# A hybrid diffusion layer on one core: squares beside the products and two engines sharing the norm stages

### What is the reference?

```python
def rmsnorm(x, g):
    y = x * lax.rsqrt(jnp.mean(x * x, axis=-1, keepdims=True) + RMS_EPS)
    return y * g

def pre(x, mod, i, g):
    return rmsnorm(x, g) * (1.0 + mod[3 * i + 1]) + mod[3 * i]

def post(x, y, mod, i, g, res_w):
    return x + res_w * mod[3 * i + 2] * rmsnorm(y, g)

# x (latent) and ctx (context), the same weights for both
x = post(x, swiglu(pre(x, mod, 0, g_pre[0]), w1_gate, w1_up, w1_down), mod, 0, g_post[0], 0.5)
# token mixing: pre, one input projection, gated DeltaNet and a 2-D DFT, one output projection w_out
x = post(x, mixer_output(...), mod, 1, g_post[1], 1.0)
x = post(x, swiglu(pre(x, mod, 2, g_pre[2]), w2_gate, w2_up, w2_down), mod, 2, g_post[2], 0.5)
```

### Which lines change?

In the last round of the first network, and in the last round of the second, ACT squares each finished tile of the output while PE still works on the following ones, and the sums over partitions are put between the products of that round. In the output projection ACT squares each pair straight from PSUM, and its sum stands behind the next pair's products. The inverse root becomes exp(-0.5 ln(x/D + eps)), both on ACT behind an explicit load of the table of functions. The gate factor is applied by ACT, the multiplication by the inverse root and the addition of the residual by DVE; in the pre norm DVE multiplies, ACT applies scale and shift and makes the high part, DVE the low part. With 256 tokens two tiles are handled by one instruction, and four work slots stand in place of two. The copy of the residual stream is a DMA; the accumulator of the second network is cleared by GpSimd (POOL). The first products of the next dense stage wait for four tiles at a time. The output is stored in four column blocks.

```diff
-        x2 = sb("x2", [P, KT, SEQ], R_XN + 32768)
+        acc3 = sb("acc3", [P, KT, SEQ], R_ACC + 16384)
...
-        v_buf = tmp("v_buf", [P, 2, TOK])
-        sq_buf = tmp("sq_buf", [P, 2, TOK])
+        wk = tmp("wk", [P, 4, TOK])
...
-            for t in range(2):
-                sp.wait_ge(out_copied, 4 * (t + 1))
-                sp.dma_start(out[0, t * P:(t + 1) * P, :], out_rows[:, t, :]).then_inc(out_sem, 16)
-            sp.wait_ge(out_sem, 32)
+            for q in range(4):
+                sp.wait_ge(out_copied, 2 * (q + 1))
+                sp.dma_start(out[0].rearrange("(t p) n -> p t n", p=P)[:, :, 512 * q:512 * q + 512],
+                             out_rows[:, :, 512 * q:512 * q + 512]).then_inc(out_sem, 16)
+            sp.wait_ge(out_sem, 64)
...
-            pool.wait_ge(units_done, PART_SLOTS + 2 * S_KV.weight)
+            pool.wait_ge(units_done, PART_SLOTS + 2 * S_KV.weight - 8)
             for t in range(4):
                 src = (ctx if t < 2 else x)[0, (t % 2) * P:(t % 2 + 1) * P, :]
                 pool.dma_start(x_again[:, t, :], src).then_inc(x_re, 16)
 
+            for q in range(4):
+                pool.wait_ge(x_ok, 4 * q + 4)
+                pool.dma_start(x1[:, 4 * q:4 * q + 4, :], acc[:, 4 * q:4 * q + 4, CTX:TOK]).then_inc(kept, 16)
...
+            pool.wait_ge(hs["vt_mm"], HEADS * PER["vt_mm"])
+            nc.gpsimd.memset(acc3[:], 0.0).then_inc(acc3_zero, 1)
...
+            def squares(r, n, a):
+
+                if n >= 4:
+                    act.wait_ge(sq_used, n - 3)
+                n0 = SQ_AT[r][0] if n < (SQ_AT[r][1] or 99) else SQ_AT[r][1]
+                nc.scalar.activation(slot_of(n, r), span(a, r, n - n0), ACT.Square).then_inc(sq_ok, 1)
...
+                    if sums is not None and u >= 19 and u % 2:
+                        r, a = sums
+                        j = (u - 19) // 2
+                        if j == 0:
+                            act.wait_ge(h_split, 2 * (G + 1))
+                        last_squares(r, a, G, j)
+                if sums is not None:
+                    last_squares(sums[0], sums[1], G, 3)
+
+            def last_squares(r, a, G, j):
+
+                per = 4 if r == 0 else 2
+                for e in range(per):
+                    n = per * j + e
+                    act.wait_ge(down_added, 1 + 16 * G + (n + 1) * (4 // per))
+                    squares(r, SQ_AT[r][0] + n, a)
...
+            def inv_root(n, N, total):
+
+                act.wait_ge(sq_used, total)
+                if n == 2:
+                    act.wait_ge(const_ok, 2)
+                nc.scalar.preload_act_table_set("natural_log_exp_and_others")
+                nc.scalar.activation(rb[:, 0:N], ps[:, 7, 0:N], ACT.Ln, scale=1.0 / D, bias=eps_b).then_inc(ln_ok, 1)
+                act.wait_ge(ln_ok, n - 1)
+                nc.scalar.activation(rb[:, 0:N], rb[:, 0:N], ACT.Exp, scale=-0.5).then_inc(rb_ok, 1)
+
+            def gate(r, n, a):
+
+                k0, k1 = items(r)[n]
+                for k in range(k0, k1):
+                    for s in range(1 if r else 0, 2):
+                        c0 = 0 if r else s * CTX
+                        nc.scalar.activation(a[:, k, c0:c0 + SEQ], a[:, k, c0:c0 + SEQ], ACT.Copy,
+                                             scale=post_g[:, s, k:k + 1]).then_inc(gated, 1)
+
+            def post(r, N, a):
+
+                inv_root(2 + 2 * r, N, SQ_AT[r][0] + len(items(r)))
+                act.wait_ge(coef_ok, (4, 6, 7)[r])
+                num = len(items(r))
+                for n in range(num + 3):
+                    if n < num:
+                        gate(r, n, a)
+                    if n >= 3:
+                        act.wait_ge(x_ok, X_AT[r] + n - 2)
+                        squares(r, SQ_AT[r][1] + n - 3, a)
+
+            def pre(r, N, dst):
+
+                num = len(items(r))
+                inv_root(3 + 2 * r, N, SQ_AT[r][1] + num)
...
+                def hi(n):
+                    act.wait_ge(v_ok, V_AT[r] + 2 * (n + 1))
+                    nc.scalar.activation(span(dst[:, 0], r, n), slot_of(n, r), ACT.Copy).then_inc(v_hi, 1)
+                for n in range(num):
+                    act.wait_ge(scaled, SC_AT[r] + n + 1)
+                    for h in range(2):
+                        k, s = (n, h) if r == 0 else (2 * n + h, 1)
+                        c0 = SEQ * h
+                        nc.scalar.activation(wk[:, n % 4, c0:c0 + SEQ], wk[:, n % 4, c0:c0 + SEQ], ACT.Identity,
+                                             scale=pre_a[:, s, k:k + 1], bias=modT[:, row, s, k:k + 1]).then_inc(v_ok, 1)
+                    if n:
+                        hi(n - 1)
+                hi(num - 1)
...
+            for n in range(KT // 2):
+                i, pr = n // 2, n % 2
+                for uu in range(4):
+                    u = 4 * pr + uu
+                    split_hi(S_OUT, i, u // 2 + 1, u % 2)
+                act.wait_ge(units_done, PART_SLOTS + 2 * S_OUT.weight + 8 * i + 4 * pr + 4)
+                e = SQ_AT[1][0] + n
+                act.wait_ge(sq_used, e - 3)
+                nc.scalar.activation(slot_of(e, 1), ps[:, 2 * pr:2 * pr + 2, 0:SEQ], ACT.Square).then_inc(sq_ok, 1)
+                nc.scalar.activation(acc2[:, 2 * n:2 * n + 2, :], ps[:, 2 * pr:2 * pr + 2, 0:SEQ], ACT.Copy)\
+                    .then_inc(in_copied, 1)
...
+            def out_copy(q):
+                for t in range(2):
+                    act.wait_ge(out_T, 2 * q + t + 1)
+                    nc.scalar.activation(out_rows[:, t, 512 * q:512 * q + 512], ps[:, 4 * t + q, :], ACT.Copy)\
                         .then_inc(out_copied, 1)
+            for n in range(KT // 2):
+                gate(2, n, acc3)
+                if n >= 3 and n % 2:
+                    out_copy((n - 3) // 2)
+            out_copy(3)
 
 
...
+            coefs(0)
+            ffn_round(S_A2, S_A2.iters - 1, ROUNDS - 1, TOK, h_parts, acc, S_A2.iters + 4, per=2)
...
+            def post(r, a, resid):
+
+                num = len(items(r))
+                dve.wait_ge(rb_ok, 2 + 2 * r)
+
+                def add(n):
...
+                        dve.wait_ge(xT_ok, KT + n + 1)
+                    dve.wait_ge(y_scaled, DONE_AT[r] + n + 1)
+                    src = ps[:, n % 4, :] if resid is None else span(resid, r, n)
+                    nc.vector.tensor_tensor(span(a, r, n), span(a, r, n), src, ALU.add).then_inc(x_ok, 1)
+                for n in range(num):
+                    dve.wait_ge(gated, GATED_AT[r] + 2 * (n + 1))
+                    nc.vector.tensor_tensor(span(a, r, n), span(a, r, n), rb_of(r), ALU.mult).then_inc(y_scaled, 1)
+                    if n:
+                        add(n - 1)
+                add(num - 1)
...
+            def pre(r, a, dst):
+
+                num = len(items(r))
+                dve.wait_ge(rb_ok, 3 + 2 * r)
+
+                def lo(n):
+                    dve.wait_ge(v_hi, VH_AT[r] + n + 1)
+                    nc.vector.tensor_tensor(span(dst[:, 1], r, n), slot_of(n, r),
+                                            span(dst[:, 0], r, n).bitcast(F32), ALU.subtract).then_inc(xn_ok, 1)
+                for n in range(num):
+                    if n >= 4:
+                        dve.wait_ge(xn_ok, XN_AT[r] + n - 3)
+                    nc.vector.tensor_tensor(slot_of(n, r), span(a, r, n), rb_of(r), ALU.mult).then_inc(scaled, 1)
+                    if n >= 2:
+                        lo(n - 2)
+                lo(num - 2)
+                lo(num - 1)
+
+            post(0, acc, None)
+            pre(0, acc, xn)
...
+            dve.wait_ge(kept, 64)
+            post(1, acc2, x1)
+            pre(1, acc2, xn2)
+            dve.wait_ge(acc3_zero, 1)
...
+            def sums(r, n, N):
+
+                n0, n1 = SQ_AT[r][0], SQ_AT[r][1] or 99
+                base = n0 if n < n1 else n1
+                e, num = n - base, len(items(r))
+                pe.wait_ge(sq_ok, n + 1)
+                if r == 0:
+                    last = mm(ps[:, 7, :], ones, wk[:, n % 4, :], e == 0, e == num - 1)
+                else:
+                    mm(ps[:, 7, 0:SEQ], ones, wk[:, n % 4, 0:SEQ], e == 0, False)
+                    last = mm(ps[:, 7, 0:SEQ], ones, wk[:, n % 4, SEQ:2 * SEQ], False, e == num - 1)
+                last.then_inc(sq_used, 1)
...
+                        if follow is not None and j < 2:
+                            pe.wait_ge(xn_ok, follow + 2 * (2 * j + b + 1))
                         wide_unit(seg, i, j0 + j, b, banks, N, a)
                 for j in range(4):
                     for b in range(2):
                         down_unit(seg, i, j0 + 8 + j, j, b, G, N, hp)
+                    if last_of is not None and j:
+                        if j == 1 and row is not None:
+                            pe.wait_ge(mod_copied, row + 7)
+                        per = 4 if last_of == 0 else 2
+                        for e in range(per):
```

(104 more changed lines are left out.)

83 lines of the change are left out of this document (24 added, 59 removed).

### What did one profiled run look like?

The page is one execution under the profiler, slowest core; times in us unless marked ns, Lnnn a source line. Parts: engine busy times, 40 slices in busy tenths (PEclk is TensorE's granted clock), DMA queues, the critical chain, the costliest instruction groups (busy, mean ns, idle before and its releaser), DMA issues. The chain is left out here.

```text
span 3363.0 us, 52856 instructions
## 1 busy us (share of the span) xinstructions
PE 3154.7 (94%) x22198; PEld 2706.2 (80%) x22198; DVE 1814.5 (54%) x2192; ACT 1068.6 (32%) x1330; POOL 11.9 (0%) x17
## 2 busy tenths in 40 slices
PE   6899999999999999999599989999797999999997
PEld 3588878878878787786388977777686999999996
DVE  3345556556555565564654645554346555555554
ACT  3222222222222222213533472222345444444433
POOL 0000000000000000000000000000000000000000
PEclk8999999999999999999799999998798999999998
DMA  9735445445455575665032520000343555555551
GB/s 322 265 107 180 143 151 192 141 144 175 144 169 189 199 277 197 212 234 181 25 101 90 167 82 3 2 2 2 113 150 104 184 179 183 175 175 186 175 182 69
DMA packets 323431, 501.87 MB, mean 149 GB/s; under 512 B 7948, under 2 KB 243988, under 8 KB 307668
## 3 DMA queue, kind: packets, MB, share of 16 engines
q1 hardware_dynamic: 321792, 494.89, 43.8%
q0 software_dynamic: 656, 4.46, 0.3%
q10 hardware_dynamic: 836, 0.33, 0.0%
HBM read 497.55 MB, written 2.10 MB: 149 GB/s over the span
## 5 line engine op out<-in xcount | busy, mean ns | idle before, releaser
L1804 PE MATMUL ps<-xn,parts 128*128 128x256 f32 (+1 forms) x11184 | 1904.7, 333 | 60.7 <-DVE xn L1405 50.3
L1804 PEld LDWEIGHTS ps<-xn,parts 128*128 128x128 f32 x11184 | 1696.0, 191 | 270.7 <-DVE xn L1405 32.3
L1191 DVE TENSOR_TENSOR parts<-raw,parts 128x1024 fp32r<-128x1024 f32 x642 | 769.2, 1222 | 578.3 <-ACT parts L641 577.0
L641 ACT ACTIVATE parts<-raw 128x1024 fp32r<-128x1024 f32 x640 | 664.9, 1055 | 1193.8 <-PE ps L1804 978.2
L1804 PE MATMUL ps<-h_parts,parts 128*128 128x512 f32 (+1 forms) x4224 | 742.2, 337 | 26.7 <-DVE h_f L1247 25.2
L1804 PEld LDWEIGHTS ps<-h_parts,parts 128*128 128x128 f32 x4224 | 648.5, 190 | 120.4 <-issue 36.0
L1268 DVE TENSOR_TENSOR acc<-acc,ps 128x256 f32<-128x256 f32 (+1 forms) x336 | 184.1, 548 | 308.8 <-PE ps L1804 308.6
L1211 DVE SCALAR_TENSOR_TENSOR macc<-raw,cs,macc 128x2048 f32<-128x2048 f32 x150 | 348.2, 2347 | 0.0
L1247 DVE TENSOR_TENSOR h_f<-silu_g,ps 128x512 f32<-128x512 f32 (+1 forms) x42 | 39.6, 942 | 223.1 <-PE ps L1804 223.1
L651 ACT ACTIVATE h_parts<-h_f 128x512 fp32r<-128x512 f32 (+1 forms) x42 | 35.1, 836 | 332.8 <-DVE h_f L1247 332.8
L1804 PE MATMUL ps<-sq_buf,c 128*128 128x256 f32 (+1 forms) x160 | 64.2, 522 | 17.1 <-ACT sq_buf L764 12.3
(11 more groups left out here) (205 smaller groups left out, 1369.5 us busy)
## 6 DMA issues: line engine op xcount, KB each, us to landing
raw<-in_w_mod SPq DMA_DIRECT2D x144, 1024.0 KB, 6.3
raw<-in_w_gate SPq DMA_DIRECT2D x88, 1024.0 KB, 5.1
raw<-in_w_up SPq DMA_DIRECT2D x88, 1024.0 KB, 5.1
raw<-in_w_down SPq DMA_DIRECT2D x88, 1024.0 KB, 5.1
raw<-in_w_in SPq DMA_DIRECT2D x41, 1024.0 KB, 5.3
raw<-in_w_out SPq DMA_DIRECT2D x16, 1024.0 KB, 5.5
x_in<-in_ctx SPq DMA_DIRECT2D x2, 1024.0 KB, 6.8
x_in<-in_x SPq DMA_DIRECT2D x2, 1024.0 KB, 12.3
```

Source lines behind the costliest of these rows:

```text
L641: nc.scalar.activation(parts[:, unit % PART_SLOTS, 0, :], raw[:, slot, b * UNIT:(b + 1) * UNIT], ACT.Copy).then_inc(hi_ready, 1)
L1191: nc.vector.tensor_tensor(parts[:, pslot, 1, :], raw[:, slot, b * UNIT:(b + 1) * UNIT], parts[:, pslot, 0, :].bitcast(F32), ALU.subtract)\
L1804: return nc.tensor.matmul(o, lhsT, rhs, start=start, stop=stop)
```

### How long did it take before?

| what | value |
|---|---|
| median of 3 runs (lowest to highest) | 3365.68 us (3365.59 to 3367.60) |
| the profiled execution, own time | 3364.76 us |
| its span | 3363.0 us |
| mean granted TensorE clock | 0.969 of full |
| PE busy | 3154.7 us (94%) |
| DVE busy | 1814.5 us (54%) |
| ACT busy | 1068.6 us (32%) |
| last product of the first network to first product of the input projection | 1578.1 to 1657.9 us |
| copy of the last output-projection pair to first product of the second network | 2502.7 to 2550.0 us |
| first of the last additions of the second network to the end | 3326.4 to 3363.0 us |

### Did it help?

Change in run time: -1.1%.

| | before | after |
|---|---|---|
| median | 3365.93 us (4 runs) | 3327.44 us (4 runs, 3327.13 to 3328.0) |
| ratio after to before, 95% interval | | 0.9885 (0.9868 to 0.9902) |
| span of the profiled execution | 3363.0 us | 3325.6 us |
| mean granted TensorE clock | 0.969 | 0.971 |
| PE busy | 3154.7 us | 3149.7 us |

The kernel became 38.5 us faster. PE is busy 5.0 us less, so 32.4 of the 37.4 us between the two spans are idle time of PE. To compare stages, three lengths are read from the trace of each kernel between points that all kernels have. S1 runs from VectorE's last product with the activation in the first network (1529.94 us after the change) to ScalarE's first copy of the input projection (1661.93). S2 runs from the last low part of the mixer's output (2388.10) to the second product with the activation in the second network (2567.83).

A forecast was written before the change was run, and what follows sets the result against it. TensorE was taken to bound the dense stages, with short chains it waits on between them; 20, about 9 and about 6 us saved in three norm stages total 35, 34 taken, giving 3332 us, range 3320 to 3346 us.

The forecast's parts named there:

- Sums: First norm stage: twelve sums between products, still about 10.7 us of PE time, tail about 2.4 us; 3 us saved.
- Roots: First norm stage: root from 4.8 us to about 2.7 us despite an exposed 1.3 us table load; twice, 4 us.
- Residual loop: First norm stage: about 1.51 us per tile before, ACT will need about 1.4 us; 2 us saved.
- a way to a slower kernel: Sums finding squares late, and clock falling to 1.2 GHz in root waits, give back over 35 us: 3375 us; slower 0.02.
- Following: Projection start: units 0 and 1 (10 us) done early, unit 2's weights split only behind the norm; about 8.5 us won.
- the shorter norm loop: First norm stage, the norm after the residual loop: 1 us saved.
- The clock term: First norm stage, with the projection's early start: 1 us of low clock saved.
- At the second network: Second stage: 384 matmuls that began only after the whole norm now follow by tiles; 4 us saved.
- Second stage: Norm stage of 256 tokens: sums 2.7 us, roots 1, paired tiles 2, following by tiles 4; about 9 us saved.
- paired tiles: Second stage: tiles handled in pairs save 2 us; in the last stage root and paired tiles together save 2 us.
- Last stage: Final norm stage: sums 3 us, root and paired tiles 2, transposes less ACT's copies 2; about 6 us saved.
- transposes less ScalarE's copies out of PSUM: Last stage: of 4.54 us of transposes only the last quarter remains, less ACT's copies among its scalings; 2 us saved.

The follow-up runs named there:

- with four and five: Changed kernel with following by tiles, sums beside products, Ln/Exp roots and ACT gate factor undone: 3346.01 us; with four work slots also made two: 3352.31 us.
- the kernel with five parts undone: Changed kernel without following by tiles, sums beside products, Ln/Exp roots and gate factor on ACT, and with two work slots for four: 3352.31 us.

### Why was the prediction right, and where it missed?

The prediction was 3332 us (3320 to 3346) on 35 us saved, 20, 9 and 6 in the three norm stages; 3327.44 us were measured, and the lengths of the three stages fell by 18.6, 12.0 and 6.2 us.

The main cause: in each norm stage TensorE waits for one serial chain of squares, sums, root, scaling and residual, and 36.8 of the 37.4 us between the two spans come from these three chains, while its busy time fell by only 5.0 us, from 3154.7 to 3149.7. By parts: the first products of the next dense stage starting on four finished tiles are worth 12.4 us (3339.86 us without it); the roots on ScalarE 7.9 us by undoing them and 5.9 by the two traces; four work slots instead of two 6.3 us, of which 1.4 may be an artefact (with two slots the norm loop of the first stage took 28.0 us, and 26.5 in the kernel before); pairs of tiles, the order of the last stage, and what else was left after five parts were undone, 15.0 us, not divided further by any run; sums beside the products 1.9 us, which is within the spread of that kernel's runs (3326.96 to 3330.94 us); and dividing the scaling between two engines costs 6.2 us, of which 4.2 lie in the last stage. (These are medians of kernels with one part undone, or with four and five; they add up to 37.3 us.)

The sums of the prediction. Its terms make 19.5 us for the first stage, 9.7 for the second and 7 for the last, 36.2 us in all; it wrote 20, 9 and 6 and took 34. Without the rounding down it would have been nearer to the 38.5 us measured, and some terms missed in opposite directions, as follows, so part of the agreement is luck.

Sums. The prediction put twelve sums of the first stage between products and a tail of 2.4 us behind them, and saved 3 us. The step failed in its count: each block's sums stand behind the next block's products, so eight stand between, and eight are left behind, 7.03 us. (Its 2.4 us for a tail of four sums did not fit its own 0.92 us each either.) The total held all the same (the time from the last hidden tile of the first network to the last sum went from 63.2 to 60.7 us), because a sum costs TensorE 0.88 to 0.90 us in either place, as the prediction had said. But the saving is not from the place: with all sums put behind the last product again the stage took 132.1 us against 132.0. The four slots made 1.3 of the 2.5 us, since ScalarE's squares no longer wait for the sums (15.22 us for sixteen with two slots, 13.89 with four). The other 1.2 us remained in the kernel with five parts undone, slots and place among them; TensorE, which had idled 1.44 us ahead of its first sum in the kernel before, did not idle there in that kernel, whose squares start on each finished tile and not behind the last one. That these squares are the reason was not tested by itself.

Roots. 4.8 us to 2.7 us was right, with 2.6 measured, the exposed table load of 1.28 us included. The Trainium skill, "ScalarE: Activation LUTs", section "Table sets: the hidden batching unit", says that ln and exp share one set and need one load; the trace agrees, no load stands between Ln and Exp. Its section "What ACT_TABLE_LOAD costs" puts a change of set at 1283 ns for the load and about 1380 ns of draining. Here the load is 1283 ns and Ln starts 0.01 us behind it, ScalarE having been idle ahead of it, so the measured 1.3 us decide. A load behind a busy ScalarE shows no more: the one at 1684.98 us stands 0.02 us behind an activation, takes 1283 ns, and the next activation starts 0.01 us behind it.

Residual loop. 2 us expected from scaling shared between ScalarE and VectorE; 27.2 us became 25.1. TensorE's clock did fall, to 0.53 of full from 1595 to 1600 us, which the prediction had named as a way to a slower kernel, but it was back at 1.00 from 1605 on, and the kernel before had the same fall: four of its transposes took 1.06 us behind the first root and 0.60 us from 1608 on. What the prediction left out is that TensorE, with 1.30 us per tile for transposes and sums, now ends the loop: it is busy without a gap from 1597.0 to 1618.4 us, and the last sum ends 3.6 us behind the last addition, where the kernel before, with additions every 1.51 us, had 1.8.

Following, that is, the next dense stage starting on the first finished tiles. Its units 0 and 1 done beside the norm, and unit 2 waiting for its weight parts, came as forecast, about 10.5 us with the shorter norm loop (1) and the clock (1): 9.7 us by the traces, 0.8 of it the norm loop; 8.6 us were lost again when only the following was undone. The clock term had the wrong sign: TensorE worked 8.2 us of the projection's start near the lower level (1629.8 to 1633.0 and 1648.4 to 1653.4), and 4.0 us in the kernel before. At the second network 4 us were expected; 3.1 are found by the traces and 2.2 by undoing it. The step missed two things: a table load of 1.28 us that ScalarE makes before it can split unit 2, which the kernel before hid beside units 0 and 1, and the 3.47 us of idle time behind those two units, after which the granted clock is 0.50 for 6.2 us (the kernel before had 6.0 us at 0.50 behind its norm). In the run with the gate factor on VectorE that idle time was 2.40 us, the clock stayed at 1.00, and the stage was 2.4 us shorter. The page "TensorE: Matmul & The Clock Gate" of the Trainium skill, Part 1, describes this as a gate that activity opens and idleness closes; the fall behind the 3.47 and 6.0 us of idle time agrees, and the 2.40 us without one show that not every idle time brings it.

Second stage. 9 us expected (9.7 by its terms), 12.0 found: this is the mis-sized sum. Its sums gave 3.7 us (2.7 forecast), the roots 1.0 (1 forecast), the residual loop 2.1 (2 forecast for paired tiles), the first products 3.1 (4 forecast), and the norm loop 2.0, from 15.7 to 13.7 us, for which the prediction had no term; with pairs kept but two slots it took 14.8 us, so about half is pairs and half slots.

Last stage. 6 us expected (3 for sums, 2 for root and paired tiles, 2 for transposes less ScalarE's copies out of PSUM), 6.2 found, but by other pieces: the sums gave 3.6 and the root 0.5, the stretch from the root to the last addition became 1.7 us longer (13.8 to 15.5), and what stands behind the last addition 3.7 us shorter (9.5 to 5.8). So the agreement of the total is luck. That ScalarE's copies stand among its scalings was seen and priced at a small reduction. It is the largest loss of the change that a run shows: with the gate factor back on VectorE the kernel took 3321.26 us, and its last stage 50.4 us instead of 54.6, with 11.3 us from the root to the last addition.

### What carries over to other kernels?

Where one engine waits for a serial chain, take length off the chain: let the next dense stage start on the first finished tiles, and give the buffers between producer and consumer enough slots; work of the bounding engine moved among its other work is not hidden, it costs the same there. A table load belongs ahead of the wait, not behind it, when the engine idles there: with square root and reciprocal the first root took 4.8 us with the load ahead and 6.1 us with it behind. The changed kernel loads behind the wait five times, with ScalarE idle 2.73 us ahead of the first load; the other order was not run there. Before work is divided between two engines, look at what else the second one does in order: a copy that waits for a third engine holds up every scaling behind it.

### What did the runs show of the hardware?

TensorE's granted clock behind a short idle time differed between kernels that differ little. Ahead of unit 2 of the second network TensorE was idle for 3.47 us in the changed kernel and then ran at a granted clock of 0.50 for 6.2 us. With the sums behind the products it was idle for 2.95 us and with the roots put back 3.38 us, and in both the clock was 0.50 for about 3 us of the work behind it. With the gate factor back on VectorE it was idle for 2.40 us and ran on at 1.00, and the stage was 2.4 us shorter. The time at the lower level ahead of the idle time differed too (3.5 us in the changed kernel, 5.9 us with the gate factor on VectorE), so these runs do not show that the idle time alone decides. A reciprocal of 512 columns took VectorE 3.35 us, a product of two tensors of the same size 0.69 us, and Ln and Exp together 1.3 us on ScalarE. Loading a table of functions took ScalarE 1.28 us, and the next instruction started 0.01 us behind it.
